# A two-layer fp32 network on one core: the idle-time products of TensorE are taken out

**Profile.** One profiled execution on the slowest core, in us unless ns is written; L12 is line 12 of the kernel. 1 busy time (PEld: TensorE's weight loads), 2 busy tenths in 40 slices (PEclk: granted clock), 3 DMA queues, 4 the chain that ended last, 5 costly groups with the idle time before them and its releaser, 6 DMA issues.

```text
span 925.2 us, 10748 instructions
## 1 busy us (share of the span) xinstructions
PE 867.7 (94%) x4248; PEld 499.1 (54%) x4248; DVE 275.3 (30%) x762; ACT 173.8 (19%) x403; POOL 51.8 (6%) x46
## 2 busy tenths in 40 slices
PE   6999996989999999998988999999999999998993
PEld 5888853964744344433435858655743444433431
DVE  2455584361512121121115114441612111121114
ACT  1341231230201010110002104552211011101001
POOL 0020100220200000000001400010200000000001
PEclk9999997999999999999999999999899999999997
DMA  9934231245769799999999540206999699999971
GB/s 331 381 129 174 99 127 55 93 172 191 265 222 386 263 346 384 397 392 395 393 397 384 181 172 16 92 24 245 399 333 382 261 359 384 395 393 394 395 302 46
DMA packets 107940, 248.71 MB, mean 269 GB/s; under 512 B 4920, under 2 KB 5504, under 8 KB 107904
## 3 DMA queue, kind: packets, MB, share of 16 engines
q1 hardware_dynamic: 102768, 241.18, 70.3%
q0 software_dynamic: 1456, 5.26, 1.7%
q10 hardware_dynamic: 3680, 1.77, 0.7%
HBM read 247.13 MB, written 1.06 MB: 268 GB/s over the span
## 4 chain that ended last, share of the span: by engine, by line
PE 77%; DMA 11%; DVE 6%; SPq 3%; issue 2%; POOL 1%; ACT 0%; POOLq 0%; PEldq 0%; DVEq 0%
PE bank L842 20%; PE bank L559 16%; DMA ring<-in_moe_w_up 10%; PE bank L874 9%; PE bank L824 5%; PE bank L883 5%; PE bank L1053 3%; PE bank L780 3%; SPq L444 3%; PE bank L568 2%; PE bank L533 2%; PE bank L539 2%; PE bank L1041 1%; DMA ring<-in_a_w_in 1%; PE bank L728 1%
## 5 line engine op out<-in xcount | busy, mean ns | idle before, releaser
L842 PE MATMUL bank<-ring,arena 128*64 128x512 f32 x960 | 215.2, 602 | 12.5 <-DMA ring<-in_moe_w_up 12.5
L1099 ACT ACTIVATE arena<-bank 128x512 f32<-128x512 f32 (+5 forms) x151 | 74.6, 499 | 559.3 <-PE bank L842 231.8
L842 PEld LDWEIGHTS bank<-ring,arena 128*64 128x64 f32 x960 | 70.9, 138 | 146.7 <-issue 145.2
L559 PE MATMUL bank<-xT,ring 128*128 128x256 f32 x640 | 147.8, 388 | 1.1 <-DMA ring<-in_a_w_in 0.7
L559 PEld LDWEIGHTS bank<-xT,ring 128*128 128x128 f32 x640 | 122.0, 194 | 18.6 <-issue 1.5
L874 PE MATMUL bank<-ring,arena 128*64 128x512 f32 x448 | 101.7, 596 | 2.0 <-DVE arena L1765 2.0
L1765 DVE COPY arena<-bank 64x512 f32<-64x512 f32 x32 | 22.2, 694 | 175.0 <-PE bank L874 175.0
L824 PEld LDWEIGHTS bank<-arena,xN 128*128 128x128 f32 x512 | 60.5, 192 | 8.3 <-issue 5.7
L824 PE MATMUL bank<-arena,xN 128*128 128x128 f32 x512 | 62.4, 276 | 1.4 <-ACT arena L1099 1.4
L874 PEld LDWEIGHTS bank<-ring,arena 128*64 128x64 f32 x448 | 31.1, 137 | 59.8 <-issue 56.0
L883 PE MATMUL bank<-arena 128*128 128x512 f32 x128 | 57.8, 594 | 1.6 <-DVE arena L1765 1.6
(11 more groups left out here) (200 smaller groups left out, 687.3 us busy)
## 6 DMA issues: line engine op xcount, KB each, us to landing
ring<-in_moe_w_gate SPq DMA_DIRECT2D x30, 2048.0 KB, 14.6
ring<-in_moe_w_up SPq DMA_DIRECT2D x30, 2048.0 KB, 16.3
ring<-in_moe_w_down SPq DMA_DIRECT2D x28, 2048.0 KB, 16.8
ring<-in_a_w_in SPq DMA_DIRECT2D x8, 2048.0 KB, 20.9
ring<-in_b_w_kv SPq DMA_DIRECT2D x4, 2048.0 KB, 22.0
ring<-in_a_w_out SPq DMA_DIRECT2D x2, 2048.0 KB, 8.4
arena<-in_moe_w_gate SPq DMA_DIRECT2D x2, 2048.0 KB, 8.4
arena<-in_moe_w_up SPq DMA_DIRECT2D x2, 2048.0 KB, 15.8
```

Source lines behind the costliest of these rows:

```text
L559: last = pe.matmul(ps(name, i)[:, 0:T], slot(n)[:, kc, ct * P:(ct + 1) * P], xT[:, kc, :], start=kc == 0, stop=kc == KC - 1)
L842: last = pe.matmul(GU[par][64 * half:64 * half + 64, :], xeT[:, kc, par * CAP:(par + 1) * CAP], w[:, :, kc, 256 * half:256 * half + 256], ...
L1099: return act.activation(out_, in_, f, **kw)
```

**Timings so far.**

| What | Before |
|---|---|
| median of 3 runs | 931.57 us (927.35 to 934.08) |
| the profiled execution: its time | 927.29 us |
| the profiled execution: its span | 925.2 us |
| PE busy | 867.7 us (94%) |
| mean granted TensorE clock | 0.972 |
| L533, the products to be taken out | 108 instructions, 29.8 us busy, 1.9% of the chain |
| share of the chain of work that ended last: PE, DMA, VectorE | 77%, 11%, 6% |
| mean DMA rate over the span | 269 GB/s |

**Task.**

```python
for l in range(DEPTH):
    if l < N_A_LAYERS:
        h = gated_deltanet_mixer(x, a_w_in[l], a_conv[l], a_A_log[l], a_dt_bias[l],
                                 a_norm_w[l], a_w_out[l])
    else:
        ...
        h = diff_attention_mixer(x, k_sh, v_sh, dist_bias, b_w_q[j], b_lambda[j],
                                 b_subln_w[j], b_w_out[j], lambda_init_for(l))
    x = layer_norm(DN_ALPHA * x + h, ln_w[l, 0], ln_b[l, 0])
    y = grouped_moe(x, router_w, router_b, moe_w_gate[l], moe_w_up[l], moe_w_down[l])
    x = layer_norm(DN_ALPHA * x + y, ln_w[l, 1], ln_b[l, 1])
```

**Patch.**

`stay_warm` and its calls are taken out. Where a `before_fill` stood only ahead of such a call, or would be waited for again by the next fill, it goes too. Nothing that the output depends on is touched.

```diff
-            def stay_warm(n, b):
-
-
-                for _ in range(n):
-                    pe.matmul(bank[b][:, 0:256], ident, cst[:, 0:256], start=True, stop=True)
-
...
             def transpose_x(r):
                 if r:
-                    before_fill(pe, f"xT{r}", 3)
-                    stay_warm((6, 12, 6)[r - 1], 7)
                     for i in range(4):
                         wait_emptied(pe, ("ya", "y0", "yb")[r - 1], i)
...
-            before_fill(pe, "o0", 0)
-            stay_warm(3, 4)
             for b in range(2):
                 wait_emptied(pe, "tt6", b)
...
                 for i in range(4):
-                    if i % 2 == 0:
-                        stay_warm((3, 1)[i // 2], 7)
                     pe.wait_ge(Sm["first_normed"], 1 + i // 2)
...
                 filled(last, lg)
-                stay_warm(4, 7)
                 pe.wait_ge(Sm["x_ready"], 8 * layer + 2)
...
-                stay_warm(2, 7)
                 pe.wait_ge(s["P_built"], 1)
...
             transpose_x(2)
-            before_fill(pe, "q", 3)
-            stay_warm(3, 0)
             xT_made(2)
...
-            before_fill(pe, "oTb", 2)
-            stay_warm(6, 4)
             for i in (2, 3):
                 turn_heads(i)
-            before_fill(pe, "xT3", 2)
-            stay_warm(2, 6)
             for i in range(4):
                 half_out(i, 1)
```

**Forecast.** TensorE's list was taken to bound the kernel, waiting at layer norms, gates and bank copies. From 931.6 us, 4 us saved and 8 us lost to the clock gave 935.6 us; predicted 935.5 us, range 926 to 946.

**Outcome.** Run time went up by 0.68%.

| | Before | After |
|---|---|---|
| median of 7 runs | 931.17 us (927.35 to 934.08) | 938.34 us (934.44 to 940.23) |
| ratio, 95% interval | | 1.0068 (1.0040 to 1.0096) |
| span of the profiled execution | 925.2 us | 932.6 us |
| PE busy, share | 867.7 us, 94% | 853.7 us, 92% |
| mean granted TensorE clock | 0.972 | 0.957 |

A forecast was written before the change was run, and what follows sets the result against it.

The forecast's parts named there:

- Most of the products' time was waiting anyway: All 54 products: mostly filled waits; the longest block, 5.57 us inside a layer norm behind the experts, was counted as nothing.
- 4 us saved where work behind a block was ready: Blocks followed by ready work: 0.85 us between transpose groups, perhaps 1.5 before the last heads, smaller ones; 4 us saved.
- the 1.5 us ahead of the last heads: Block before the last heads: perhaps 1.5 of its 2.75 us comes back, as ready work follows it.
- 8 us lost to the clock: Layer 0's output projection, routing and first expert, q projection, last routing: three or four low-clock stretches, 8 us lost.
- A low stretch costs 1.7 to 3.4 us: Behind an idle time 1.7 us; around a routing 3.4 us, if TensorE sets the pace.
- DMA can't take it back: Early in each layer's experts, loads wait for slots that TensorE frees, so DMA can't recover the 8 us lost.
- The strongest way to slower: Output and q projections, both first experts: low clock held much longer, some 18 us more, 950 us; slower by over 1%: 0.27.

**Why the prediction was right, and which of its terms were not.**

The main cause: without the products TensorE runs at its low clock, 1.2 GHz, behind and inside the waits for layer norms, routings and gates. In the six stretches around those waits the work took 127.2 and 127.9 us in two profiles with all products out, and 121.7 us before; the kernel went from 931.2 to 938.3 us. The last four of them, from the end of the first output projection on, took 72.7 and 72.8 us against 68.9 us, so 3.8 to 3.9 us are tied to the missing products in both profiles. The rest is up to 1.9 us in the output projection of layer 0, which not every execution pays, and 1 to 3 us that are not tied to a place of the change. With the 42 products back everywhere but ahead of the output projections, the stretches took 122.6 us and the kernel 1.0039 (1.0019 to 1.0059) of before in place of 1.0068 (1.0041 to 1.0095); these intervals overlap, the stretches are 4.7 us apart. With all 54 in the list but 2 columns wide, they took 135.7 us (the last four 78.1 us) and the kernel 1.0104: the work of the products keeps the clock, not their presence.

**The time.** The prediction was 935.5 us in a range of 926 to 946 us, no change by the 1% measure but above the kernel before. Measured were 938.3 us, 0.7% more than before. The sum was right in its sign, and 2.8 us short: less came back than the 4 us expected (some 1.6 us), and some 9 us were lost in place of 8.

**Most of the products' time was waiting anyway.** Right. They had 29.8 us of busy time, and TensorE's busy time fell by 14 us only, for what is left runs slower. In the longest block (5.57 us) 0.7 us came back, and nothing had been counted there. The two products ahead of each layer's first gather took 1.03 us and gave back nothing: in layer 0 before they ended at 250.5 us, just as VectorE finished what the gather waits for.

**4 us saved where work behind a block was ready.** Too much. The step that fails is the 1.5 us ahead of the last heads: TensorE idles 2.61 us there now, for six products that took 2.75 us, and the heads start no earlier relative to the work before. 0.5 us came back at the first chunk product, where a gap of 1.3 us, filled by three products, became a wait of 0.8 us, and 0.7 us in the layer norm. Between the two groups of transposes, where 0.85 us was expected, the time from the first transpose to the output projection fell from 5.0 to 4.6 us. That makes some 1.6 us in all. That a block ran back to back into the work behind it didn't show that the work was ready: it was as long as the wait.

**8 us lost to the clock.** Right in size, in part wrong in places. The six stretches grew by 5.6 us net of the 1.1 us that came back inside them, so some 6.7 us were lost there; over the whole span it was 7.4 and 1.6, some 9 us, of which 1.5 us arose ahead of the first product taken out and do not come from the change. Named were the output projection of layer 0 (1.9 us more, as said), its routing and first expert, the q projection and the last routing. The first expert and the q projection lost nothing: 13.95 us for the first expert's 64 instructions and 14.05 us for q's first 64 in both kernels. What was slow were the transposes ahead of q, 3.52 us for 1.94 us. And the output projection of layer 1, which was not named, lost 1.7 us behind a wait of 2.61 and one of 0.94 us.

**A low stretch costs 1.7 to 3.4 us.** Right for a projection (1.9 and 1.7 us), too much for a routing. The 3.4 us were read from the last routing of the kernel before, with TensorE taken to set the pace; in two kernels that kept the routings' products and ran there at a higher clock, the same stretch took 21.8 us for 22.4 us, so it had cost 0.6 us. In the routing of layer 0 the clock was at 0.50 to 0.65 over 12 us (244 to 256 us), and the stretch grew by 0.8 us; in that of layer 1, where the kernel before had a low stretch itself, by 0.4 us. VectorE's selection sets the time there for the most part, and TensorE can be slow beside it for nothing: in layer 0 there are 11.5 us from the first transpose of the routing to the first product that needs the selection, before and after. The low time grew by 28 us, which would be 14 us at half speed, and some 9 us were paid.

**DMA can't take it back.** Right in its effect: the lag of 4.3 us at the first expert of layer 0 was still 4.3 us some 150 us later, at the first wait for DMA (404.1 and 408.5 us). The 1.6 us that layer 0's experts then gave back, and the 1.7 us that layer 1's cost, come from where a slow pair of expert products fell, ahead of a further wait for DMA or behind the last one.

**The strongest way to slower,** a low clock held through tens of microseconds of the projections, did not come: the clock was at 1.00 again from 212 us on in the first projection, 5 us after its start, and at 0.93 over 644 to 648 us in the last one, which began at 640.6 us.

One thing stays open: whether the four products ahead of the projection of layer 0 bring anything. Of the five profiles without them the projection took 27.7 us in three (the second one with all products out, only the routings' kept, all but the projections' kept) and 29.6 us in two (the first one with all out, only the layer norms' kept).

**What to carry to other kernels.**

Work that only keeps TensorE busy is worth what the clock gives back behind it, and its own time costs nothing as long as it is no longer than the wait; taking 54 such products out freed some 1.6 us and lost some 9 us, part of it by chance. Fill a run of waits as a whole or look at the whole of it: with only the products ahead of the two output projections kept, the low stretch moved behind them and cost more there (25.4 and 27.2 us from projection to first expert, for 22.6 and 22.8 us with no products at all). That is from one profile; in one profile with no products at all the first projection was fast (27.7 us) and the stretch behind it no longer than in the other (22.8 us). To price a low clock, count only the time at the low level in which TensorE sets the pace; here some 9 us were paid where the mean clock says 14 us, and in the routing of layer 0 the stretch grew by 0.8 us for some 10 us at the low level, where the kernel before had some 3 us (clock 0.74 and 0.83 over 240 to 248 us).

**What the runs showed of the hardware that was not expected.**

- A wait needn't be paid by the work behind it. With a wait of 3.9 us empty in all of them, the projection behind it took 29.6 us in two executions and 27.7 us in three. In the latter the low stretch fell into the wait and the transposes, as the granted clock of 0.57 over 206 to 210 us and of 1.00 over 210 to 214 us shows in the kernel with only the routings' products, whose projection began at 211.12 us.
- Ahead of the first chunk product all the kernels have the same work, but for the block of three products (1.56 us before), yet it began between 179.9 and 187.4 us in eight profiles. In the latest of them, with all products out, the clock was 0.50 over 180 to 190 us; in the kernel before it was 1.00 over 175 to 192 us, and 32 instructions ahead of that product took 2.08 us there and 3.67 us in the latest. This stage may account for much of the scatter of the runs (925.2 to 935.0 us for the kernel before); that is not shown. The Trainium skill, "TensorE: Matmul & The Clock Gate", Part 1, "The HAM clock gate (the "warmup" mystery)", says that the number of slow matmuls differs between runs of the same kernel; the two profiles of the kernel with all products out agree, with 2.52 and 3.67 us for the same 32 instructions, and 182.3 and 187.4 us for the start of the first chunk product.
- Products of 2 columns in place of 256 did not keep the clock: it was 0.50 over 208 to 216 us, at the head of the output projection of layer 0, and the kernel took 1.0104 of before.
